# Where the attention ticks stand inside the projection units of a hybrid encoder layer

## The chip, the core and the metric

The kernel runs on one core of a Trainium2 chip. Its engines work side by side, each through its own list of instructions in order: TensorE (PE, matmuls; its weight loads are shown as PEld), VectorE (DVE), ScalarE (ACT), GpSimd (POOL) and SyncE (SP, which issues most DMAs). They wait for each other by semaphores. The metric is the time of one launch on the device in microseconds, as the median of several runs.

## The reference

One encoder layer is applied to two groups of tokens with shared weights: a prompt of 512 tokens and a sample of 256, both 1024 wide, in fp32. Cut to what matters:

```
h = rmsnorm(x, g_mix)
z = h @ w_in                      # 1024 -> q,k,v of branch A and B, and two gates
ya = axial_gqa(qa, ka, va) @ w_a_out            # 8 query heads, 2 key heads
yb = dilated_attention(qb, kb, vb) @ w_b_out    # 3 groups of 4 heads: windows 128, 512, 2048, dilations 1, 4, 16
x = x + (sigmoid(ga) * ya + sigmoid(gb) * yb) @ w_out
h = rmsnorm(x, g_mlp)
x = x + square(relu(h @ w_up)) @ w_down
y = rmsnorm(x, g_final)
```

## The kernel before

The 768 tokens lie in six tiles of 128 rows (four of the prompt, two of the sample). A product in fp32 is made of three matmuls of split operands (hi x hi, hi x lo, lo x hi; lines 966 to 968). The weights of the projections come in chunks of 128 rows and up to 512 columns, through a ring of 16 slots: a DMA loads a chunk, ScalarE casts its high part (step "hi", line 1271, ring_hi), GpSimd subtracts for the low part (line 883, ring_lo).

**Blocks and units.** A block is a set of 512 columns of a weight matrix; a unit is one block's product for one token tile, accumulated in one of the two banks of unit_ps over its 8 chunks, three matmuls each. The blocks around the change are, in this order: qk0 (queries and keys of group 0 of branch B), v12 (values of groups 1 and 2), qk1 and qk2 (queries and keys of groups 1 and 2). Each has six units. A unit's result is taken out by ScalarE (line 1415 for qk units into tok, line 1421 for v12) and, in qk units, turned by the rotary angles on VectorE (lines 1746 to 1752).

**The order written out by hand.** make_schedule writes one list of steps; each engine runs through it and issues its own part of each step. So every engine meets the steps in the same order. The function unit(name, i, count, rate, cut, between) writes a unit in `rate` parts: after each part but the last it calls attend (or `between`); after the last it writes up to two "hi" steps, casts of later chunks (there are some in the first four units of each of these blocks, and none in the fifth and sixth). After the unit, rotated_unit puts the step turn_qk of an older unit of queries and keys, usually the one two units before.

**Attention as ticks.** Attention is cut into attention units (branch A: one head and one query tile; "band": group 0; "class": groups 1 and 2). They are worked on in pairs. Each call of attend advances a counter, the tick i, and writes:

```
            if early:
                steps.append(("scores_pair", i))
            if 0 <= i - 2 < len(units):
                steps.append(("turn_p", i - 2))
            if paired and not early:
                steps.append(("scores_pair", i))
            if paired:
                steps.extend([("softmax", i), ("softmax", i + 1)])
            if 0 <= i - 3 < len(units):
                steps.append(("pv", i - 3))
```

`paired` is true at even ticks. Early is true from the second pair of branch B on. scores_pair computes the scores of units i and i+1 (line 1047 in branch A, 1073 in B) into the two banks of score_ps. softmax is the maximum on VectorE (L1901, or L1924 to L1927), then the exponential on ScalarE (L1531); in branch A the step "divide" then scales the probabilities on VectorE (L1934, L1937). turn_p transposes one unit's probabilities on TensorE (L1086), and ScalarE copies them to probsT (L1543). pv issues matmuls for odd units only, and then for the pair (L1110), with both units' probsT.

**Turns and their banks.** All transpositions (turn_qk L1214, turn_q L1185, turn_p L1086) share the two banks of turn_ps in turn. Turn n waits until the bank of turn n-2 is free:

```
            def wait_bank(eng, sems, n):
                if n >= 2:
                    eng.wait_ge(sems[n % 2], n // 2)
```

The bank is freed by ScalarE's copy for turn_qk (L1509, qkT or qkT_c) and turn_p (L1543), and by VectorE's q_lo (L1647) for turn_q. In a qk unit ScalarE's copy L1415 into tok waits (wait_tok) until the older turn_qk has read that buffer.

After the four blocks come the gates and branch outputs (ga0 to ya1), the output projection (wo0, wo1) and the MLP; they are not touched. A tick that finds no attention unit ready writes nothing and doesn't advance the counter; this happens at tick 68, which needs a transposed tile of qk2 that is there only later.

Of the kernel before, what the change touches and what calls it, by code (L numbers as in the profile page):

```python
# [156 lines left out]
def make_schedule():  # L157
# [25 lines left out]
    def unit(name, i, count, rate=0, cut=2, between=None):  # L183

        need = len(owner) - owner[::-1].index(name)
        cuts(max(0, need - state["cut"]))
        assert state["cut"] >= need
        for j in range(rate - 1):
            steps.append(("part", name, i, sizes[name] * j // rate, sizes[name] * (j + 1) // rate))
            (between or attend)()  # L190
        steps.append(("unit", name, i))

        cuts(cut)
        if i == count - 1:
            finished.add(name)

    def next_unit():

        if branch_a:
            last_keys = branch_a[0][2][0][1] + branch_a[0][2][0][2] - 1  # L200
            return branch_a.pop(0) if ("kva", last_keys) in turned and "scaled" in state else None
        if len(units) % 2:

            return (classes if units[-1][0] in "12" else band).pop(0)
        if classes and ("qk" + classes[0][0], classes[0][1] + 1) in turned:
            return classes.pop(0)
        if band and ("qk0", TILES - 1) in turned:
            return band.pop(0)
        return None

    def prepare():

        while branch_a and len(units) < state["tick"] + 2:
            new = next_unit()
            if new is None:
                return
            units.append(new)
            if new[2][0][0] == 0:
                steps.append(("turn_q", new[1]))

    def attend(count=1):


        for _ in range(count):

            for entry in list(fresh):
                entry[1] += 1
                if entry[1] > 2:
                    turned.add(entry[0])
                    fresh.remove(entry)  # L230
            i = state["tick"]
            prepare()
            if len(units) == state["tick"] and (branch_a or band or classes):
                new = next_unit()
                if new is None:
                    return
                units.append(new)
                if new[0] != "A":
                    units.append(next_unit())
            paired = i < len(units) and i % 2 == 0  # L240
            early = paired and i and units[i - 1][0] != "A"
# [10 lines that stand above are left out]
            if paired and units[i][0] == "A":  # L252
                steps.extend([("divide", i), ("divide", i + 1)])
            state["tick"] += 1
# [3 lines left out]
    def turn_next():  # L258
        b, t = waiting.pop(0)
        steps.append(("turn_qk", b, t))  # L260
        fresh.append([(b, t), 0])

    def rotated_unit(name, t, rate=0, between=None):

        unit(name, t, TILES, rate, between=between)
        waiting.append((name, t))
        while len(waiting) > 2:
            turn_next()
# [33 lines left out]
    steps.append(("scale_q",))  # L302
    state["scaled"] = True
    attend_late = iter((prepare, lambda: None))
    for name, rate in (("qk0", 3), ("v12", 3), ("qk1", 3), ("qk2", 3)):
        for t in range(TILES):
            if name == "v12":
                unit(name, t, TILES, rate)
                if waiting:
                    turn_next()  # L310
            else:
                rotated_unit(name, t, rate, (lambda: next(attend_late, attend)()) if (name, t) == ("qk0", 0) else None)
            attend(1)

    while band:
        attend(1)
# [57 lines left out]
class Plan:  # L374


    def __init__(self):
        self.blocks, self.units, self.steps = make_schedule()
        self.chunks = [c for _, chunks in self.blocks for c in chunks]
        self.start, self.index, self.size = {}, {}, {}  # L380
        n = 0
        for b, (name, chunks) in enumerate(self.blocks):
            self.start[name], self.index[name], self.size[name] = n, b, len(chunks)
            n += len(chunks)
        self.owner = [b for b, (_, chunks) in enumerate(self.blocks) for _ in chunks]
        self.unit_no, self.turn_no, self.qk_no = {}, {}, {}
        self.split_no = {}
        for s in self.steps:
            if s[0] == "unit":
                self.unit_no[s] = len(self.unit_no)  # L390
            elif s[0] in ("turn_qk", "turn_q", "turn_r", "turn_p", "spread", "turn2"):
                self.turn_no[s] = len(self.turn_no)
                if s[0] == "turn_qk":
                    self.qk_no[s] = len(self.qk_no)
                elif s[0] not in ("turn_p", "turn_r", "spread", "turn2"):
                    self.split_no[s] = len(self.split_no)

        self.landed, self.landed_total = [], [0] * RING
        for n, c in enumerate(self.chunks):
            self.landed_total[n % RING] += 16 * len(c)  # L400
            self.landed.append(self.landed_total[n % RING])
# [1834 lines left out]
```

## Time and profile before

| | |
|---|---|
| time of 3 runs, median | 1090.08 us (1088.72 to 1090.6) |
| the profiled execution's own time | 1089.77 us |
| its span, first to last instruction | 1087.9 us |
| TensorE busy | 1062.8 us (98%) |
| VectorE, ScalarE, GpSimd busy | 663.8, 527.5, 512.6 us |
| mean granted clock of TensorE | 0.997 |

The span is that of one profiled execution; its own time is a little longer, since it holds what lies around the instructions. Busy times are the union of an engine's instructions. Matmuls are pipelined: the shown end of one may lie behind the start of the next, so a step is best read from start to start. The granted clock is a share of the full 2.4 GHz.

### The profile page before, as it was taken

How to read it: one execution, taken by the hardware profiler on the slowest of the kernel's cores; microseconds unless marked ns; L12 is line 12 of the kernel's file. 1: busy time of each engine (PE TensorE's matmuls, PEld its weight loads, DVE VectorE, ACT ScalarE, POOL GpSimd, SP SyncE). 2: the span in 40 equal slices, each digit the busy share in tenths (PEclk: the TensorE clock that was granted, in tenths of full speed). 3: DMA queues.
4: the chain of work that ended last, by engine and by line, in shares of the span. 5: the costliest groups of instructions: out<-in, count | busy, mean ns of one | idle time of the engine just before them, and what ended most of it. 6: DMA issues, size and time to landing. Idle time of an engine off the chain costs nothing.

```text
span 1087.9 us, 16484 instructions
## 1 busy us (share of the span) xinstructions
PE 1062.8 (98%) x5946; PEld 944.4 (87%) x5946; DVE 663.8 (61%) x1046; ACT 527.5 (48%) x1015; POOL 512.6 (47%) x258
## 2 busy tenths in 40 slices
PE   7999999999999999999999899999999999999996
PEld 6877788887889999999888888989898989899895
DVE  6466544655543335321724897877868687787776
ACT  6626555555665312221405753636363654646364
POOL 5422011020203320440914497777687777776773
PEclk9999999999999999999999999999999999999999
DMA  9511020202002211130530231312121121313102
GB/s 301 192 40 39 1 78 1 79 1 79 1 12 68 82 39 46 52 97 4 203 124 1 78 97 59 97 58 76 59 77 59 59 95 39 100 54 96 58 19 116
DMA packets 53494, 77.10 MB, mean 71 GB/s; under 512 B 5696, under 2 KB 32704, under 8 KB 53440
## 3 DMA queue, kind: packets, MB, share of 16 engines
q1 hardware_dynamic: 51216, 72.61, 20.5%
q10 hardware_dynamic: 2224, 3.77, 1.0%
q8 instruction: 34, 0.56, 0.2%
q14 instruction: 20, 0.16, 0.0%
HBM read 73.17 MB, written 3.19 MB: 70 GB/s over the span
## 4 chain that ended last, share of the span: by engine, by line
PE 93%; DVE 4%; issue 2%; ACT 1%; DMA 0%; DVEq 0%; SPq 0%; ACTq 0%
PE unit_ps L966 13%; PE unit_ps L968 12%; PE unit_ps L967 12%; PE score_ps L1137 4%; PE score_ps L1136 4%; PE score_ps L1134 4%; PE out_ps L1110 3%; PE turn_ps L1086 3%; PE out_ps L1167 3%; PE out_ps L1169 3%; PE out_ps L1168 3%; PE turn_ps L1167 2%; PE turn_ps L1168 2%; PE turn_ps L1169 2%; PE unit_ps L1137 2%; PE unit_ps L1136 2%
## 5 line engine op out<-in xcount | busy, mean ns | idle before, releaser
L883 POOL TENSOR_TENSOR ring_lo<-ring_whole,ring_hi 128x512 fp32r<-128x512 f32 x108 | 142.8, 1344 | 365.2 <-ACT ring_hi L1271 365.1
L966 PE MATMUL unit_ps<-ring_hi,act_hi 128*128 128x512 f32 x336 | 144.0, 429 | 1.4 <-DVE act_lo L2145 1.4
L967 PE MATMUL unit_ps<-ring_lo,act_hi 128*128 128x512 f32 x336 | 132.1, 393 | 0.0
L968 PE MATMUL unit_ps<-ring_hi,act_lo 128*128 128x512 f32 x336 | 132.0, 393 | 0.0
L914 POOL TENSOR_TENSOR lo_B<-raw_B,w_hi 128x1024 fp32r<-128x1024 f32 x32 | 92.9, 2903 | 39.9 <-ACT w_hi L1280 31.9
L966 PEld LDWEIGHTS unit_ps<-ring_hi,act_hi 128*128 128x128 f32 x336 | 75.2, 224 | 16.6 <-issue 7.0
L966 PE MATMUL unit_ps<-act_hi,ring_hi 128*128 128x384 f32 x256 | 87.0, 340 | 0.3 <-DVE mix_part L2077 0.2
L968 PE MATMUL unit_ps<-act_hi,ring_lo 128*128 128x384 f32 x256 | 85.7, 335 | 0.0
L967 PE MATMUL unit_ps<-act_lo,ring_hi 128*128 128x384 f32 x256 | 85.6, 334 | 0.0
L968 PEld LDWEIGHTS unit_ps<-ring_hi,act_lo 128*128 128x128 f32 x336 | 75.2, 224 | 9.7
L967 PEld LDWEIGHTS unit_ps<-ring_lo,act_hi 128*128 128x128 f32 x336 | 76.1, 226 | 7.9
L1271 ACT ACTIVATE ring_hi<-ring_whole 128x512 fp32r<-128x512 f32 x108 | 63.7, 624 | 21.0 <-DMA ring_whole<-in_w_in 12.1
L1731 DVE TENSOR_TENSOR gate<-unit_ps,x_rms_row 128x384 f32<-128x384 f32 x32 | 17.8, 557 | 90.7 <-PE unit_ps L968 90.7
L914 POOL TENSOR_TENSOR lo_S<-raw_S,w_hi 128x1024 fp32r<-128x1024 f32 x24 | 68.0, 2844 | 10.7 <-ACT w_hi L1280 10.7
L1280 ACT ACTIVATE w_hi<-raw_A 128x1024 fp32r<-128x1024 f32 x32 | 33.8, 1057 | 80.0 <-PE score_ps L1169 40.8
L1426 ACT ACTIVATE gate<-gate 128x384 f32<-128x384 f32 x32 | 16.8, 525 | 110.0 <-DVE gate L1731 110.0
L914 POOL TENSOR_TENSOR lo_T<-raw_T,w_hi 128x1024 fp32r<-128x1024 f32 x24 | 57.7, 2404 | 20.6 <-ACT w_hi L1280 20.6
L1136 PE MATMUL score_ps<-a_lo_T,w_hi 128*128 128x384 f32 x192 | 64.5, 336 | 0.0
L914 POOL TENSOR_TENSOR lo_A<-raw_A,w_hi 128x1024 fp32r<-128x1024 f32 x18 | 45.5, 2529 | 40.1 <-ACT w_hi L1280 40.1
L1134 PE MATMUL score_ps<-a_hi_T,w_hi 128*128 128x384 f32 x192 | 64.1, 334 | 0.0
L1543 ACT ACTIVATE probsT<-turn_ps 128x512 f32<-128x512 f32 (+2 forms) x72 | 40.1, 559 | 33.2 <-PE turn_ps L1086 33.1
L1901 DVE TENSOR_REDUCE neg_max<-score_ps 128x1 f32<-128x512 f32 (+1 forms) x40 | 27.5, 686 | 41.3 <-PE score_ps L1047 41.3
(309 smaller groups left out, 2980.9 us busy)
## 6 DMA issues: line engine op xcount, KB each, us to landing
raw_A<-in_w_up SPq DMA_DIRECT2D x32, 512.0 KB, 4.5
raw_B<-in_w_down SPq DMA_DIRECT2D x32, 512.0 KB, 3.3
ring_whole<-in_w_in SPq DMA_DIRECT2D x48, 256.0 KB, 4.7
ring_whole<-in_w_in SPq DMA_DIRECT2D x64, 128.0 KB, 3.0
ring_whole<-in_w_out SPq DMA_DIRECT2D x16, 256.0 KB, 3.9
xT<-in_x_turned SPq DMA_DIRECT2D x16, 192.0 KB, 4.0
x_in<-in_x_prompt SPq DMA_DIRECT2D x4, 512.0 KB, 7.6
ring_whole<-in_w_a_out SPq DMA_DIRECT2D x16, 128.0 KB, 2.8
```

Source lines behind the costliest of these rows:

```text
L883: pool.tensor_tensor(ring_lo[:, slot, :], ring_whole[:, slot, :], ring_hi[:, slot, :].bitcast(F32), ALU.subtract).then_inc(lo_cut, 1)
L914: pool.tensor_tensor(w_lo[home][:, :], w_raw[home][:, :], w_hi[W_HI_SLOT[m]][:, :].bitcast(F32), ALU.subtract).then_inc(w_ready, 1)
L966: pe.matmul(out, sta[0], mov[0], start=first, stop=False)
L967: pe.matmul(out, sta[0], mov[1], start=False, stop=False)
L968: return pe.matmul(out, sta[1], mov[0], start=False, stop=last)
L1134: pe.matmul(out, whi[:, k, cols], a_hi[b][:, k, :], start=start and k == 0, stop=False, skip_group_check=True)
L1136: pe.matmul(out, whi[:, k, cols], a_lo[b][:, k, :], start=False, stop=False, skip_group_check=True)
L1137: last = pe.matmul(out, wlo[:, k, cols], a_hi[b][:, k, :], start=False, stop=k == 3, skip_group_check=True)
L1167: pe.matmul(out, uhi, whi[:, q, :], start=start and q == 0, stop=False, skip_group_check=True)
L1168: pe.matmul(out, uhi, wlo[:, q, :], start=False, stop=False, skip_group_check=True)
L1169: last = pe.matmul(out, ulo, whi[:, q, :], start=False, stop=q == 1, skip_group_check=True)
L1271: act.activation(ring_hi[:, slot, :], ring_whole[:, slot, :], ACT.Copy).then_inc(hi_cut, 1)
```

## The change

The units of qk0, v12, qk1 and qk2 are written in two parts rather than three, so one tick stands in the middle of a unit; and behind each unit (and behind its turn_qk) attend is called for two ticks rather than one. The very first unit, qk0 of tile 0, has a `between` of its own that yields prepare first and a function that does nothing second; with two parts it is called once only.

```
-    for name, rate in (("qk0", 3), ("v12", 3), ("qk1", 3), ("qk2", 3)):
+    for name, rate in (("qk0", 2), ("v12", 2), ("qk1", 2), ("qk2", 2)):
         for t in range(TILES):
             if name == "v12":
                 unit(name, t, TILES, rate)
                 if waiting:
                     turn_next()
             else:
                 rotated_unit(name, t, rate, (lambda: next(attend_late, attend)()) if (name, t) == ("qk0", 0) else None)
-            attend(1)
+            attend(2)
```

## Rows read from the trace of the kernel before

**Rows 1.** Windows: the stage's busy time by engine, PEclk, DMA share, GB/s
```profile
78.00:324.00 246.00, 243.61 (x1621) 201.28 (x1619) 132.91 (x365) 139.60 (x352) 40.45 (x32) 1.00 0.11 35
```

**Rows 2.** Waits of TensorE, 70 to 340: us in total, times, longest
```profile
PE turn_ps L1086 <- ACT qkT L1509: 1.4, 2, 0.9
PE turn_ps L1086 <- DVE probs L1937: 0.9, 1, 0.9
```

**Rows 3.** Timeline of TensorE: start, length, instruction; a turn_p and a pv inside units
```profile
207.85 0.60 PE L1086 MATMUL turn_ps<-ident,probs 128*128 128x128 f32 x4
...
208.65 0.40 PE L967 MATMUL unit_ps<-ring_lo,act_hi 128*128 128x512 f32 x1
208.89 0.40 PE L968 MATMUL unit_ps<-ring_hi,act_lo 128*128 128x512 f32 x1
...
211.97 1.09 PE L1110 MATMUL out_ps<-probsT,v_a 128*64 128x128 f32 x16
...
213.45 0.39 PE L967 MATMUL unit_ps<-ring_lo,act_hi 128*128 128x512 f32 x1
```

**Rows 4.** Timeline of TensorE: a pv with a transposition behind it
```profile
330.19 1.09 PE L1110 MATMUL out_ps<-probsT,v_b 128*64 128x128 f32 x16
331.21 0.66 PE L1214 MATMUL turn_ps<-ident,tok 128*128 128x128 f32 x4
```

**Rows 5.** Timeline of TensorE and ScalarE: end of unit qk0,3
```profile
112.90 0.60 PE L1214 MATMUL turn_ps<-ident,tok 128*128 128x128 f32 x4
113.33 0.60 PE L1086 MATMUL turn_ps<-ident,probs 128*128 128x128 f32 x4
...
115.85 0.63 PE L1086 MATMUL turn_ps<-ident,probs 128*128 128x128 f32 x4 [0.53 <-ACT qkT L1509]
...
115.12 0.59 ACT L1509 ACTIVATE qkT<-turn_ps 128x512 f32<-128x512 f32 x1
```

**Rows 6.** Timeline: end of unit v12,1
```profile
157.97 0.60 PE L1214 MATMUL turn_ps<-ident,tok 128*128 128x128 f32 x4
...
159.79 0.59 ACT L1509 ACTIVATE qkT<-turn_ps 128x512 f32<-128x512 f32 x1
```

**Rows 7.** Timeline: end of unit qk0,5
```profile
136.49 0.63 PE L1086 MATMUL turn_ps<-ident,probs 128*128 128x128 f32 x4 [0.87 <-ACT qkT L1509]
...
137.07 0.68 DVE L1647 TENSOR_TENSOR q_lo<-turn_ps,q_hi 128x512 fp32r<-128x512 f32 x1
```

**Rows 8.** Timeline of TensorE and ScalarE: end of unit qk1,3
```profile
242.16 0.60 PE L1214 MATMUL turn_ps<-ident,tok 128*128 128x128 f32 x4
...
244.31 0.92 PE L1073 MATMUL score_ps<-qkT 64*128 64x384 f32 x4
245.16 0.55 PE L1086 MATMUL turn_ps<-ident,probs 128*128 128x128 f32 x3
...
244.37 0.59 ACT L1509 ACTIVATE qkT_c<-turn_ps 128x512 f32<-128x512 f32 x1
```

**Rows 9.** Timeline: end of unit qk1,1, which has no turn_qk
```profile
222.11 0.60 PE L1086 MATMUL turn_ps<-ident,probs 128*128 128x128 f32 x4
...
223.83 0.59 ACT L1543 ACTIVATE probsT<-turn_ps 128x512 f32<-128x512 f32 x1
```

**Rows 10.** Timeline: unit qk2,2's turn_qk, and a copy behind class exponentials
```profile
292.85 0.60 PE L1214 MATMUL turn_ps<-ident,tok 128*128 128x128 f32 x4
...
300.41 0.36 ACT L1543 ACTIVATE probsT<-turn_ps 128x256 f32<-128x256 f32 x1
```

**Rows 11.** Timeline row of a long wait after wo1, and windows (columns as in rows 1)
```profile
611.86 0.63 PE L1201 MATMUL turn_ps<-ident,xn 128*128 128x128 f32 x4 [2.17 <-DVE a_lo_B L1647]
...
135.00:139.00 4.00, 3.13 (x20) 2.69 (x18) 1.73 (x5) 2.15 (x4) 0.00 (x0) 1.00 0.67 192
...
613.30:616.70 3.40, 3.40 (x13) 3.40 (x12) 2.87 (x5) 3.38 (x6) 1.28 (x2) 0.50 0.00 0
616.70:620.00 3.30, 3.30 (x21) 3.30 (x20) 1.74 (x2) 3.30 (x5) 0.40 (x1) 1.00 0.00 0
```

More of the change, by code:

```diff
@@ L304, in make_schedule @@
     attend_late = iter((prepare, lambda: None))
-    for name, rate in (("qk0", 3), ("v12", 3), ("qk1", 3), ("qk2", 3)):
+    for name, rate in (("qk0", 2), ("v12", 2), ("qk1", 2), ("qk2", 2)):
         for t in range(TILES):
@@ L312, in make_schedule @@
                 rotated_unit(name, t, rate, (lambda: next(attend_late, attend)()) if (name, t) == ("qk0", 0) else None)
-            attend(1)
+            attend(2)
     while band:
```

## The prediction, made before the change was run

> **What bounds the kernel now.** I read the stage's row first, then the waits, then the timeline of the engines. In the stage that the change touches (units qk0, v12, qk1, qk2) TensorE is busy 243.61 of 246 us, VectorE and ScalarE a little over half of it [rows 1]; and the waits of TensorE in it come to 2.3 us in three places [rows 2]. So the stage lasts as long as TensorE's instruction list, plus whatever that list has to wait for. A change of order can do two things here: make the list itself shorter, by fewer switches between unit and attention, or make TensorE wait for ScalarE or VectorE, whose results it now finds finished.
>
> **The new order.** Every unit still has 8 chunks and three ticks; only the third tick's place moves. Before, a unit ran 2 chunks, tick, 3 chunks, tick, 3 chunks, transposition of an older unit (turn_qk), tick. After, it runs 4 chunks, tick, 4 chunks, turn_qk, tick, tick. The first unit gets one tick more (it had one, now two, the second empty), so the numbering becomes: unit k (0 to 23) has tick 3k-1 in its middle and 3k and 3k+1 at its end. A tick i always transposes the probabilities of attention unit i-2; an even tick also issues two units' scores and one product with V (pv). So the units alternate. *Even k*: turn_qk, turn_p, scores, pv, turn_p. *Odd k*: turn_qk, turn_p, turn_p, scores, pv (from unit qk1,3 on the scores stand ahead of the second turn_p). The lists of attention units, of turn_q and of casts keep their order, since all of them go by ticks; no DMA is added or moved against the units whose end releases it. In the last unit both plans lack the transposed tiles for tick 68, so eleven units of either kind count.
>
> **What it saves.** A turn_p alone inside a unit takes 0.80 us from its start to the unit's second matmul; of that one matmul's step is 0.24 [rows 3]. Two transpositions in a row follow each other after 0.43 [rows 5]. A turn_p that stands ahead of another one in place of the unit so saves 0.80 - 0.24 - 0.43 = 0.13. From the start of pv to the unit's second matmul it is 1.48, and pv followed by a transposition takes 1.02 [rows 3, 4]: 1.48 - 0.24 - 1.02 = 0.22. Eleven odd units give 11 x 0.13 = 1.4, eleven even ones 11 x 0.22 = 2.4: together 3.8 us. The low bound is nothing saved. The Trainium skill (TensorE: Matmul & The Clock Gate, Part 2) says that the drain of one matmul overlaps the fill of the next; by that rule the order of instructions would cost nothing and the saving would be 0, so the net loss would be 12.4 rather than 8.6. The rows differ, since the step after a switch is longer than 0.24, and I go by them.
>
> **What it adds: three turns on two banks.** All transpositions take the two turn_ps banks in turn, and a turn waits until ScalarE has copied the one before the last. At an odd unit's end the second turn_p is the third turn, and needs the bank of turn_qk. ScalarE's list runs in order: the unit's own copy (which in a qk unit waits for turn_qk itself), two casts of ring chunks (in the first four units of a block), and only then the copy that frees the bank. Unit qk0,3 shows it in the trace: turn_qk starts at 112.90, its copy ends at 115.12 + 0.59 = 115.71, and the third turn starts at 115.85, 0.15 later [rows 5]. Before, two chunks stood between and hid most of it. With T for the start of turn_qk the bank is free at T + 2.95 in a qk unit with casts; in v12,1 the copy ends at 160.38, so T + 2.56 [rows 6]; without casts I take T + 1.90, from like rows of qk1,5. Behind the waiting turn stand the scores, pv and the whole next unit; and VectorE's and ScalarE's softmax of those scores.
>
> *Attention A, third turn at T + 0.87 (two times 0.43):* qk0,3 waits 2.95 - 0.87 = 2.08. It waited 0.69 before (its idle time of 0.53 and the 0.16 by which a matmul's shown end passes the next one's start [rows 3, 5]), so 1.39 are new. v12,1 waits 2.56 - 0.87 = 1.69, less some 0.16 that it waits now: 1.53. Sum 2.9.
>
> *qk0,5:* here a turn_q stands between, and its bank is freed by VectorE's q_lo, which ends at 137.07 + 0.68 = 137.75; the last turn_p comes 0.43 after the one at 136.49 and would wait from 136.92 to 137.90 [rows 7]: 1.0.
>
> *Bands and classes, scores ahead:* in qk1,3 the copy ends at 244.96, T + 2.80 again; the third turn comes after two turns and scores of 0.85, at about T + 1.6 [rows 8], and waits 1.3. The same for qk2,1; qk2,3, with scores of 1.1, waits 1.0; qk1,5, without casts, 0.1. Sum 3.7.
>
> *No turn_qk (qk0,1, v12,3, qk1,1):* banks are free, but pv now follows in the same stop the turn_p whose copy it needs. In qk1,1 that copy ends at 223.83 + 0.59 = 224.42, T + 2.31 [rows 9]; pv would come after two turns and scores, some 1.6 after T as the third turn does in qk1,3, and waits until T + 2.46: 0.85. The other two, from like rows, 0.8 and 0.7. Sum 2.35.
>
> *Even units:* the third turn comes only after scores and pv, at T + 2.5 to T + 2.9, against T + 2.95: 0.15, 0.4 and 0.4 in qk0,2, qk1,2 and qk2,2. After class scores ScalarE has eight exponentials before it copies the new last turn_p: in qk2,2 that copy starts at 300.41, T + 7.56 [rows 10], about when the next pv (after 4 chunks of 0.7, scores and a turn) wants it: 0.8 over three units. Sum 1.75.
>
> *Start:* the first turn_p waits 0.9 now for its softmax [rows 2]; four chunks stand ahead of it in place of five, one chunk being three steps of 0.24: 0.7.
>
> The rest of the softmax stays hidden: from scores to the second unit's probabilities takes some 4.4 us, and the shortest way back is scores, pv, four chunks and a turn, over 5 us. If that cover went, each of the twenty-two stops would wait for the difference.
>
> **The sum.** 2.9 + 1.0 + 3.7 + 2.35 + 1.75 + 0.7 = 12.4 of new waits, less 3.8: +8.6 us. Nothing after the stage takes it back: its waits are for results of the same order, and the loads there are released by ends of units. The profiled execution took 1089.77 (span 1087.9), so 1098.4, which is 0.8% over the median of 1090.08; the two stand 0.03% apart.
>
> **The rivals.**
>
> *The waits don't come (faster).* If the bank of turn_qk were free when the third turn asks, only the saving would be left: 1089.8 - 3.8 = 1086.0. For it speaks that the trace has just 1.4 us of this wait in all [rows 2]; against it that the two chunks which hide it go, and that the copy's time is set by the casts ahead of it, not by the order of ticks. It decides from the point where the waits at the ends come to less than 3.8 in all, under a third of my sum. Chance 0.09.
>
> *Only the waits that the trace already knows come.* Those of attention A with turn_qk, qk0,5 and the start: 2.9 + 1.0 + 0.7 - 3.8 = +0.8, so 1090.6. For it: bands and classes put scores between the turns, and I place their third turns from single rows. Against: the same copy, just as late, in qk1,3 [rows 8]. Chance 0.09.
>
> *The clock falls after the longer waits.* At 611.86 a turn ends a wait of 2.17 us, and shortly after it the granted clock is 0.50, the 1.2 GHz level: 13 matmuls in the 3.40 us from 613.3, against 21 in the 3.30 after it [rows 11]. That stretch cost 3.40 - 13 x 3.30/21 = 1.4 us. The waits of 1.3 to 2.1 us in qk0,3, v12,1, qk1,3, qk2,1 and at the start might each bring one: 5 x 1.4 = 7, so 1105.4. Against it: around the wait of 0.87 in the stage the clock stays at 1.00 [rows 11], and only one of the five is about as long as the one at 611.86. The Trainium skill (TensorE: Matmul & The Clock Gate, on HAM oscillation and on depth-cycling of the PSUM queue) warns of just this, of idle gaps between groups of matmuls that bring the clock down; here the one stretch at 0.50 agrees, and the shorter gaps don't. Chance 0.17.
>
> **How the numbers follow.** My forecast has 0.65: 1098.4, between about 1094 and 1102 for errors of a few tenths in a dozen places and for a saving between 0 and 5. With most of the clock's case and part of the small one the range becomes 1091.5 to 1105. The measurement can tell 0.2% (2.2 us). Slower by more than that: 0.65 + 0.17 + 0.01 = 0.83; within it: 0.08; faster: 0.09.
>
> **What would show it.** The waits of turn_ps L1086 for ScalarE's qkT copy L1509 rise from 1.4 us in two places to some 7 to 9 in about ten; a new wait of pv L1110 for probsT L1543 has some 3 us; q_lo L1647 appears with about 1. The stage's TensorE idle time rises accordingly and its span by 8 to 9 us, and stages after it keep their lengths. Steps of 0.43 between turns and of 1.02 from pv to a turn would confirm the saving. I am wrong if the third turns start with no idle time ahead of them, or if probabilities (VectorE L1937 or ScalarE L1531) become what turns wait for, or if the clock row of the stage falls under 1.00.

## The result and the profile after

| | before | after |
|---|---|---|
| median | 1089.59 us (4 runs) | 1102.97 us (4 runs, 1100.77 to 1103.23) |
| ratio, 95% interval | | 1.0118 [1.0102, 1.0134] |
| the profiled execution's own time | 1089.77 us | 1102.84 us |
| its span | 1087.9 us | 1101.0 us |
| mean granted clock | 0.997 | 0.995 |

The change makes the kernel 13.4 us slower. The forecast was 8.6 us slower, 1098.4 us. The measured time lies within the stated range (1091.5 to 1105) and 1 us above the forecast's own span (1094 to 1102).

The windows view of the changed kernel (columns as in [rows 1]) shows the longer stage, and then the only stretch in it at half clock, with a like stretch behind it:

```profile
78.00:337.00 259.00, 245.09 (x1626) 202.85 (x1624) 136.06 (x365) 138.71 (x353) 40.23 (x32) 0.99 0.11 34
119.80:123.10 3.30, 3.30 (x21) 2.73 (x20) 2.77 (x9) 1.67 (x4) 0.00 (x1) 0.50 0.00 0
123.20:126.50 3.30, 3.30 (x18) 2.72 (x17) 0.15 (x1) 0.60 (x1) 0.00 (x0) 1.00 0.00 0
```

TensorE is busy 245.09 of 259 us, so 13.9 us are idle; before it was 2.4 of 246 [rows 1]. The work is nearly the same (1626 matmuls in this count against 1621), so most of the loss is idle time. Its waits, from 70 to 345 us (us in total, times, longest):

```profile
PE turn_ps L1086 <- ACT qkT L1509: 4.3, 3, 1.9
PE turn_ps L1086 <- ACT qkT_c L1509: 4.0, 5, 1.3
PE out_ps L1110 <- issue: 1.8, 3, 0.7
PE turn_ps L1086 <- DVE probs L1937: 1.6, 1, 1.6
PE turn_ps L1086 <- DVE q_lo L1647: 1.5, 2, 0.8
PE out_ps L1110 <- ACT probsT L1543: 0.5, 1, 0.5
```

[Rows 2] had two lines here. 8.3 us now go to turns that wait for ScalarE's copies of turn_qk, in eight places; pv waits 2.3 us in four; turns wait 1.5 us for q_lo and 1.6 us for the first softmax. Where "issue" is named, it is ScalarE's probsT copy too: in one of the three, ScalarE makes the two copies of the stop from 189.05 to 190.12, and pv starts at 189.73, when the first of them is done.

The end of unit qk0,3 (timeline of TensorE) is the place to read the mechanism, beside [rows 5]:

```profile
111.52 1.09 PE L1110 MATMUL out_ps<-probsT,v_a 128*64 128x128 f32 x16
112.55 0.50 PE L966 MATMUL unit_ps<-ring_hi,act_hi 128*128 128x512 f32 x1
112.88 0.39 PE L967 MATMUL unit_ps<-ring_lo,act_hi 128*128 128x512 f32 x1
113.11 0.40 PE L968 MATMUL unit_ps<-ring_hi,act_lo 128*128 128x512 f32 x1
113.34 0.40 PE L966 MATMUL unit_ps<-ring_hi,act_hi 128*128 128x512 f32 x1
...
115.42 0.60 PE L1214 MATMUL turn_ps<-ident,tok 128*128 128x128 f32 x4
115.86 0.60 PE L1086 MATMUL turn_ps<-ident,probs 128*128 128x128 f32 x4
118.36 0.63 PE L1086 MATMUL turn_ps<-ident,probs 128*128 128x128 f32 x4 [1.91 <-ACT qkT L1509]
...
119.83 1.97 PE L1110 MATMUL out_ps<-probsT,v_a 128*64 128x128 f32 x16
121.73 0.80 PE L966 MATMUL unit_ps<-ring_hi,act_hi 128*128 128x512 f32 x1
...
122.75 0.59 PE L968 MATMUL unit_ps<-ring_hi,act_lo 128*128 128x512 f32 x1
123.17 0.39 PE L966 MATMUL unit_ps<-ring_hi,act_hi 128*128 128x512 f32 x1
```

And ScalarE's timeline there:

```profile
116.12 0.58 ACT L1415 ACTIVATE tok<-unit_ps,x_rms 128x384 f32<-128x384 f32 x1 [1.87 <-PE turn_ps L1214]
116.59 1.14 ACT L1271 ACTIVATE ring_hi<-ring_whole 128x512 fp32r<-128x512 f32 x2
117.63 0.58 ACT L1509 ACTIVATE qkT<-turn_ps 128x512 f32<-128x512 f32 x1
```

The second turn follows the first by 0.44, the third follows the second by 2.50 us. From turn_qk's start at 115.42 the third turn begins after 2.94 us; the prediction's T + 2.95 stands in these rows, and so does its list: the unit's own copy, two casts of 1.14 us together, and only then the copy that frees the bank. Behind that wait the clock falls in this execution. From pv's start at 119.83 four instructions take until 123.17, 3.34 us; the same four take 1.82 from 111.52 to 113.34. That is 1.5 us for the half-clock stretch.

**The account.** Between the first copies of units qk0,0 and qk2,5 on ScalarE lie 241.44 us before and 253.62 us after: +12.2. I summed the steps of TensorE over this stretch from start to start, each against the same pair of instructions where nothing waits: waits of 3.2 us before and 16.0 after, so 12.8 new; 1.5 for the clock; and what is left, 12.2 - 12.8 - 1.5, is -2.1: the switches saved. The other 0.9 us of the span's 13.1 lie ahead of the stage and behind it; the first copy of qk0,0 alone stands at 82.4 to 84.2 us in the eleven profiles of this study.

### The profile page after: what moved, and what is told of

Same layout as the page of the kernel before. It is cut to its first block, busy times and chain, and to the rows that moved or that the text cites. A ratio compares the mean times of both kernels' runs of the same rounds, so it can differ in the third digit from the quotient of the medians.

```text
span 1101.0 us, 16484 instructions
## 1 busy us (share of the span) xinstructions
PE 1064.3 (97%) x5946; PEld 946.1 (86%) x5946; DVE 663.7 (60%) x1046; ACT 526.3 (48%) x1015; POOL 511.3 (46%) x258
## 3 DMA queue, kind: packets, MB, share of 16 engines
HBM read 73.17 MB, written 3.19 MB: 69 GB/s over the span
## 4 chain that ended last, share of the span: by engine, by line
PE 89%; DVE 4%; ACT 3%; issue 3%; POOL 2%; DMA 0%; DVEq 0%; SPq 0%; ACTq 0%; POOLq 0%
PE unit_ps L966 13%; PE unit_ps L968 12%; PE unit_ps L967 12%; PE score_ps L1137 4%; PE score_ps L1136 4%; PE score_ps L1134 4%; PE out_ps L1110 3%; PE turn_ps L1086 3%; PE out_ps L1167 3%; PE out_ps L1169 3%; PE out_ps L1168 3%; PE turn_ps L1167 2%; PE turn_ps L1168 2%; PE turn_ps L1169 2%; PE unit_ps L1137 2%
## 5 line engine op out<-in xcount | busy, mean ns | idle before, releaser
L966 PE MATMUL unit_ps<-ring_hi,act_hi 128*128 128x512 f32 x336 | 140.8, 419 | 1.4 <-DVE act_lo L2145 1.4
L1086 PE MATMUL turn_ps<-ident,probs 128*128 128x128 f32 x264 | 41.3, 278 | 11.4 <-ACT qkT L1509 4.3
```

The source lines that it names most:

```text
L966: pe.matmul(out, sta[0], mov[0], start=first, stop=False)
L1086: last = pe.transpose(turn_ps[n % 2][:, b * P:(b + 1) * P], probs[:, u % P_BUFS, b * P:(b + 1) * P], ident[:, :])
```

## The experiments

**Theory 1** is that of the prediction: turns at the end of a unit wait for banks of turn_ps which ScalarE frees late, since the casts stand ahead of the copy in its list. **Theory 2**, the rival: two ticks at one place bring the softmax of a pair too late for its next use, on VectorE and ScalarE, and the waits at the banks only show that those engines are behind. The expectation of e1 also names a **theory 3**: that the loss is the half clock alone. Every kernel was timed beside the kernel before on the same chip (medians 1089.46 to 1089.64).

### e1: the casts behind the end ticks

```
-        unit(name, t, TILES, rate, between=between)
+        unit(name, t, TILES, rate, cut=0, between=between)
...
-                unit(name, t, TILES, rate)
+                unit(name, t, TILES, rate, cut=0)
...
             attend(2)
+            cuts(2 if t < TILES - 1 else 0)
```

> The changed kernel with one thing moved: the two casts of ring chunks that ScalarE issued right after a unit now stand behind the unit's last two ticks. If the loss is the wait for a turn bank (theory 1: ScalarE frees the bank of turn_qk only after its two casts), the bank comes free about 1.05 us earlier at each end with casts: the waits at the third turns fall from 2.07, 1.68, 1.45, 1.34 and 0.90 us to about 1.0, 0.7, 0.4, 0.3 and 0, the waits of pv for probsT in qk0,1, v12,3 and qk1,1 (0.6 to 0.8 each) go, some 7.8 us in all, and the half-clock stretch after the longest wait with them: about 1094. If the loss is the softmax, which comes back to TensorE too late when two ticks stand together (theory 2), the casts matter little: 1101 to 1104. If it is the clock alone (theory 3), 1101.

Measured: 1090.62 us (1089.39 to 1091.33), ratio 1.0009 [1.0, 1.0019]. The waits of TensorE, as above:

```profile
PE turn_ps L1087 <- ACT qkT L1510: 2.2, 3, 0.9
PE turn_ps L1087 <- DVE q_lo L1648: 0.8, 1, 0.8
PE turn_ps L1087 <- DVE probs L1938: 0.5, 1, 0.5
PE turn_ps L1087 <- ACT qkT_c L1510: 0.5, 2, 0.2
PE out_ps L1111 <- issue: 0.2, 1, 0.2
```

13.7 us of waits became 4.2, by moving two casts of some 0.57 us each past two ticks. The ticks stand where they stood, so the mere order of ticks isn't the loss; nor is theory 3, since 12.4 us came back and the half-clock stretch cost 1.5. Theory 2 isn't out by this run alone, since the exponentials stand behind the casts in ScalarE's list too; e3 and e4 decide on it. The run gained more than I expected: the waits of pv went too (2.3 to 0.2), the first softmax's wait fell from 1.6 to 0.5, and one of the two for q_lo is gone. No half-clock stretch follows qk0,3.

### e2: turn_qk in the middle of the unit

```
+    def older_turn():
+        if len(waiting) > 1 or (waiting and "v12" in finished_or_open):
+            turn_next()
+            fresh[-1][1] = -1
+        attend()
...
+            unit(name, t, TILES, rate, between=(lambda: next(attend_late)()) if (name, t) == ("qk0", 0) else older_turn)
+            if name != "v12":
+                waiting.append((name, t))
             attend(2)
```

> The changed kernel with turn_qk of the older unit moved from the unit's end to its middle, ahead of the tick there; casts and ticks stay. Theory 1 (banks): at the ends no third turn is left except in qk0,5, so turns no longer wait for qkT; but pv now meets the copy of its turn_p behind the casts at all eight odd ends that have casts, 0.6 to 0.85 us each: about 4 us less waiting, and no half-clock stretch, 1097 to 1098. Theory 2 (softmax late): turn_qk no longer stands between scores and the next turn_p, so a little more waiting, 1103 to 1105.

Measured: 1095.64 us (1093.92 to 1097.05), ratio 1.0053 [1.0037, 1.007], 1.4 us below the lower of theory 1's numbers. The largest of its 9.9 us of waits:

```profile
PE out_ps L1119 <- issue: 3.8, 7, 0.8
PE turn_ps L1095 <- DVE q_lo L1656: 1.8, 1, 1.8
PE turn_ps L1095 <- DVE probs L1946: 1.6, 1, 1.6
PE turn_ps L1095 <- ACT probsT L1552: 1.4, 3, 0.6
```

With only two turns at the end, no turn waits for a qkT copy any more: 8.3 us became none. But the casts still stand ahead of the probsT copies, and pv waits for those. So the cost needs both: three turns on two banks, and casts ahead of the copies. Taking out the third turn alone gave back 7.3 of the 13.4 us, moving the casts alone (e1) 12.4.

### e3 and e4: the end ticks apart in odd, or in even units

e3 cuts the odd units in three parts, of 4, 2 and 2 chunks, so that one of the two end ticks comes 2 chunks ahead of the end; e4 does it in the even units. The first tick stays where the change puts it.

```
+            apart = t % 2 == 1 and (name, t) not in (("qk0", 0), ("qk0", 1))
+            rate, at = (3, (0, 4, 6, 8)) if apart else (2, None)
...
-            attend(2)
+            attend(1 if apart else 2)
```

> The changed kernel with the two end ticks taken apart in the odd units alone (from qk0,3 on): 4 chunks, tick, 2 chunks, tick, 2 chunks, turn_qk, tick. Even units keep their doubled stop. Theory 1: the waits of the odd ends go (2.07, 0.94, 1.68, 0.64, 0.80, 1.45, 0.2, 1.34, 0.90: 10 us) and the half-clock stretch with them, and some 0.8 us of saved switches is given back: about 1092. Theory 2 or a loss spread evenly over all doubled stops: about half of the loss is left, 1096 to 1097.

> The counterpart: the end ticks taken apart in the even units alone (from qk0,2 on), odd units keep their doubled stop. Theory 1: the odd waits stay; the even ones (0.38, 0.57, 0.36, perhaps the 0.9 for q_lo) go, and the even units' saved switches of some 1.6 us are given back: 1102 to 1103, no gain. A loss spread evenly over all doubled stops: 1096 to 1097.

Measured: e3 1090.53 us (1089.89 to 1091.25), ratio 1.001 [1.0, 1.002]; e4 1102.69 us (1101.41 to 1104.0), ratio 1.0126 [1.0109, 1.0143]. The largest waits of e3 (4.0 us in all), then of e4 (13.8):

```profile
PE turn_ps L1089 <- DVE probs L1940: 1.6, 1, 1.6
PE turn_ps L1089 <- DVE q_lo L1650: 0.8, 1, 0.8
PE turn_ps L1089 <- ACT qkT_c L1512: 0.6, 2, 0.3
```

```profile
PE turn_ps L1089 <- ACT qkT L1512: 6.2, 4, 1.9
PE turn_ps L1089 <- ACT qkT_c L1512: 3.4, 3, 1.3
```

The loss sits in the odd units, where the order is turn_qk, turn_p, turn_p. In e3 the even units still have both ticks at their end, and it stands 12.4 us below the changed kernel. e4 is no better than the changed kernel, though half of its doubled ticks are gone. By the rule of the ticks the scores of an even stop are needed again 4 chunks later, those of an odd stop 8 chunks later. A softmax that comes late would so show in the even stops first, which e3 keeps; theory 2 falls with this pair.

### e5: e1 and e3 together

The edits of e1 and e3 in one kernel.

> Both cures together: casts behind the ticks, and the end ticks of odd units taken apart (even units keep the doubled stop). By theory 1 the waits left by the second cure shrink too: the first turn_p's wait for its softmax from 1.6 us to 0.5 (as the first cure showed), pv's waits of 0.5 and 0.5 and the 0.6 for qkT_c go; q_lo's 0.8 stays. So some 2.7 us below that kernel's 1090.5: about 1088, a little under the kernel before. If the two cures take away the same waits only: 1090.

Measured: 1086.47 us (1085.7 to 1086.95), ratio 0.9969 [0.9957, 0.9981], faster than both kernels and 1.5 below its expectation. All that is left of the waits of TensorE:

```profile
PE turn_ps L1090 <- DVE probs L1941: 0.5, 1, 0.5
PE out_ps L1114 <- issue: 0.2, 1, 0.2
```

The end of unit qk0,3, from its timeline:

```profile
112.60 0.60 PE L1218 MATMUL turn_ps<-ident,tok 128*128 128x128 f32 x4
...
113.78 0.59 ACT L1513 ACTIVATE qkT<-turn_ps 128x512 f32<-128x512 f32 x1
```

The copy starts 1.18 us after turn_qk, against 2.21 in the changed kernel (115.42 to 117.63): the difference is 1.03 us, the two casts. Its stage takes 238.25 us, 3.19 less than before.

### e6: the kernel before with the casts late

The edits of e1 on the kernel before, with its three parts and `attend(1)`.

> The kernel before (three parts, one tick each) with its two casts behind the unit's last tick. It waits 2.3 us in the stage: 0.9 for the first softmax and 0.53 in qk0,3 stand behind casts and should go, the 0.87 in qk0,5 (no casts there) stays. Theory 1: about 1.5 us less, 1088.0. If casts that come later hold up something else (the copies of the next tick, or the ring): 1089.5 or more.

Measured: 1089.55 us (1086.95 to 1090.16), ratio 0.9993 [0.9984, 1.0002]: no difference that can be told. The stage did get shorter, 240.07 us against 241.44: its waits are 1.5 us in place of 2.3, of which 0.9 in qk0,5 were there before and 0.6 are new, at two pv. The median doesn't show it. In the profiled execution the stage begins 1.55 us later (84.17 against 82.62), and of the eleven executions eight have a mean clock of 0.996 or 0.997 and take 1089.15 to 1090.16; three have 0.998 and take 1086.95 to 1087.96. So e5's gain isn't that of the later casts alone.

### e7: the rows of every unit in line

The price of a switch in [rows 3] needed a test: those rows are from units which read every fourth column of the activations. Here, in the kernel before, all units read their columns in line.

```
-            if name in ("v12", "qk1", "qk2"):
+            if name in ():
```

> The kernel before, with the units of v12, qk1 and qk2 reading 128 neighbouring columns of act_hi and act_lo as weights in place of every fourth (prompt) or every second (sample): branch B's groups 1 and 2 then attend over the wrong tokens, everything else is as it was. It prices the return to a unit after a tick, which takes 0.43 to 0.46 us in tiles 0 to 3 of these blocks and 0.31 to 0.34 in their tiles 4 and 5 and in qk0. If the stride of the weight loads is the reason: 36 returns x 0.12 = 4.3 us, and 12 units x 24 steps of 0.238 that become 0.233, 1.4 us: about 1083.9. If it is not the loads' stride: 1089.5.

Measured: 1084.09 us (1083.73 to 1085.56), ratio 0.9951 [0.9936, 0.9966]. The weight loads of act_hi, grouped by line and form (us in total, mean ns), are these in the kernel before, from 140 to 176 us (every fourth column), 182 to 198 (every second) and 106 to 128 (in line):

```profile
L967 PEld LDWEIGHTS unit_ps<-ring_lo,act_hi 128*128 128x128 f32 x27 | 8.6, 319 | 0.0
...
L967 PEld LDWEIGHTS unit_ps<-ring_lo,act_hi 128*128 128x128 f32 x11 | 2.1, 195 | 0.3
...
L967 PEld LDWEIGHTS unit_ps<-ring_lo,act_hi 128*128 128x128 f32 x17 | 3.2, 189 | 0.4
```

In e7, from 140 to 176 us:

```profile
L967 PEld LDWEIGHTS unit_ps<-ring_lo,act_hi 128*128 128x128 f32 x27 | 5.1, 189 | 0.7
```

And in e7's timeline of TensorE, where a unit goes on after a pv:

```profile
210.96 1.09 PE L1110 MATMUL out_ps<-probsT,v_a 128*64 128x128 f32 x16
211.99 0.50 PE L966 MATMUL unit_ps<-ring_hi,act_hi 128*128 128x512 f32 x1
212.32 0.40 PE L967 MATMUL unit_ps<-ring_lo,act_hi 128*128 128x512 f32 x1
```

319 ns became 189, and the unit's first step after pv fell to 0.33. In [rows 3] pv starts at 211.97 and the second matmul at 213.45, 1.48 later; here from 210.96 to 212.32 it is 1.36. The stage takes 235.71 us against 241.44. By the steps, 4.5 us of this are in the 38 returns to units of every fourth column (441 ns to the second matmul, 319 in e7), and 1.1 in their other steps (237 ns against 231). So without a switch a load of 319 ns costs little; behind a switch it is in the open.

### e8: turn_qk in the middle, casts late

e2 with the edits of e1.

> The changed kernel with both the casts behind the ticks and turn_qk in the unit's middle; all doubled stops kept. Theory 1: pv no longer finds its turn_p's copy behind the casts (3.8 us of waits go), the turns' 1.4 us for probsT mostly too, the first softmax comes 1.1 earlier; the waits for q_lo (1.8 and 0.8) stay: 1095.6 - 6.5 = about 1089, level with the kernel before. If doubled stops cost something besides these waits: 1092 or more.

Measured: 1088.85 us (1086.58 to 1090.02), ratio 0.9991 [0.9982, 1.0]. The largest of its 3.1 us of waits:

```profile
PE turn_ps L1096 <- DVE q_lo L1657: 1.8, 1, 1.8
PE turn_ps L1096 <- ACT probsT L1553: 0.8, 3, 0.3
```

pv's 3.8 us of e2 are gone with the casts out of the way, as theory 1 has it. Not better than e5: some turns still find their bank busy.

### e9: no two ticks at one place

e5 with the even units apart too, which takes the eleven doubled stops of e5 apart and changes nothing else.

```
-            apart = t % 2 == 1 and (name, t) not in (("qk0", 0), ("qk0", 1))
+            apart = (name, t) not in (("qk0", 0), ("qk0", 1))
```

> The fastest kernel so far (1086.5; its stage from the end of the first unit to the end of the last is 238.25 us) with the end ticks taken apart in the even units too, so that no stop is doubled any more except behind the first two units: it prices the saving of a doubled stop by itself. That kernel waits nowhere behind its even stops. If a doubled even stop saves 0.22 us in units that read every fourth column and 0.10 in the others, as the rows of the kernel before have it, ten of them save 1.8 us: stage 240, time 1088.2. If the saving is only what follows from the steps measured in the changed kernel (some 2 us for odd and even together), about 1.2: 1087.7. If order costs nothing: 1086.5.

Measured: 1089.49 us (1087.02 to 1090.15), ratio 0.9995 [0.9986, 1.0004], above all three numbers of the expectation. One wait of 0.9 us came that I hadn't expected, at a turn_p behind a turn_q in qk0,2:

```profile
PE turn_ps L1090 <- ACT qkT L1513: 0.9, 1, 0.9
```

From the two stages: e9's takes 240.00 us, e5's 238.25, so 1.75 more. By the steps, the new wait brings 1.04, and 1.1 of e5's small waits are gone; that leaves 1.8 us for eleven stops, 0.17 each. So in these two traces a doubled stop in an even unit saves time. That the stage comes out at the 240 of the expectation is luck in part: the wait it didn't foresee and the small waits that went cancel out. The medians stand 3.0 us apart (on two chips), the two profiled executions 1.1 (1087.52 and 1086.44; e9's has no half-clock stretch after the stage, e5's has one): seven of e9's eleven executions have a mean clock of 0.996 or 0.997 and 1089.4 to 1090.15 us, the other four 0.998 and 1087.02 to 1087.79.

## Why the prediction was right, and where it was off

**The new waits** were 12.4 in the prediction and 12.8 us in the steps of the trace. The parts that were counted came to 11.9; that the sums agree so well owes 0.9 to waits that were not seen. By its parts:

| part | predicted | measured |
|---|---|---|
| third turn in qk0,3 and v12,1 | 2.9 | 2.9 (waits of 2.07 and 1.69, less what was there) |
| qk0,5, q_lo | 1.0 | 0.9 |
| qk1,3, qk2,1, qk2,3, qk1,5 | 3.7 | 3.7 (1.35, 1.34, 0.91, 0.09) |
| pv without a turn_qk | 2.35 | 2.1 (0.80, 0.66, 0.60) |
| even units | 1.75 | 1.7 |
| start | 0.7 | 0.7 (1.75 against 1.07) |
| turn_p in the middle of qk0,3 | not seen | 0.7 (0.91 against 0.25) |
| two small ones in qk1,1 and qk2,1 | not seen | 0.2 |

The right answer came from counting positions: which turn of a stop needs which bank, and when ScalarE's list comes to the copy. e1, e3 and e5 show that cause. Against the rival "only the waits that the trace already knows" speak the bands and classes, with 3.7 us; "the waits don't come" is what e5 brings about by other edits.

**The wait that was missed.** In qk0,2 a turn_q stands between the end's turns, and the next turn_p but one, in the middle of qk0,3, needs its bank; VectorE's q_lo frees it. Three views of the changed kernel, TensorE, VectorE and GpSimd:

```profile
110.07 0.63 PE L1086 MATMUL turn_ps<-ident,probs 128*128 128x128 f32 x4 [0.75 <-DVE q_lo L1647]
```

```profile
105.71 1.20 DVE L1902 SCALAR_TENSOR_TENSOR neg_max<-neg_max,q_scale 128x1 f32<-128x1 f32 x1
...
109.24 0.68 DVE L1647 TENSOR_TENSOR q_lo<-turn_ps,q_hi 128x512 fp32r<-128x512 f32 x1
```

```profile
104.39 2.51 POOL L883 TENSOR_TENSOR ring_lo<-ring_whole,ring_hi 128x512 fp32r<-128x512 f32 x2 [7.53 <-ACT ring_hi L1271]
```

And VectorE and GpSimd in the kernel before:

```profile
103.87 1.20 DVE L1902 SCALAR_TENSOR_TENSOR neg_max<-neg_max,q_scale 128x1 f32<-128x1 f32 x1
```

```profile
102.54 2.52 POOL L883 TENSOR_TENSOR ring_lo<-ring_whole,ring_hi 128x512 fp32r<-128x512 f32 x2 [6.72 <-ACT ring_hi L1271]
```

q_lo ends at 109.92 and the turn begins at 110.07. Ahead of it on VectorE a 128x1 instruction, which elsewhere takes 0.16 us, takes 1.20 and ends at 106.91; GpSimd's two subtractions end at 106.90. e3, with the same order there, has both the wait (0.8) and a length of 1.20; e1 casts later, GpSimd begins at 107.97 only, the instruction takes 0.16 there, and the wait is gone. But the hold is not new. The kernel before has it too, and there the turn waited 0.25 for q_lo. In both, q_lo ends as long after the start of the stop's scores (6.46 us from 101.63 before, 6.44 from 103.48 after). What the change moved is the turn: without the wait it would come 5.7 us after the scores, and before 6.4, since the middle tick stands 4 chunks behind the stop in place of 5. The prediction says that only the third tick's place moves, and counts the missing chunk at the start alone; it followed the turns to the end of a stop and not to the next one, and it never looked at GpSimd. That the wait would be gone without the hold of 1.04 us is read from these rows and e1; no run moved GpSimd alone.

**The saving was too large: 3.8 predicted, 2.1 us measured.** The step that failed is the price of a switch taken from [rows 3] for all units. Its 0.44 and 0.46 at the return belong to units that read every fourth column; the others return in 0.31 to 0.34 (112.55 to 112.88 above). With those, 0.13 becomes 0 for an odd unit and 0.22 becomes 0.09 for an even one. Six of the eleven of either kind read every fourth column: 6 x 0.13 + 6 x 0.22 + 5 x 0.09 = 2.6; the other 0.5 stays open. The steps that stand in place of a return held: 0.43 to 0.44 from turn to turn and 1.02 to 1.03 from pv to a turn, where nothing waits. e7 shows the cause of the two prices, e9 that the even stops' share is real. That the saving would be 0, as the prediction drew it from the Trainium skill (TensorE: Matmul & The Clock Gate, Part 2), is not borne out either.

**The clock.** By the number alone this rival did better: 1102.97 lies 2.4 us from its 1105.4 and 4.6 from the forecast. The terms tell the two apart. The rival asked for five stretches at half clock; the profile has one, behind the longest wait of 1.91 us, and it cost 1.5. The waits of 1.5, 1.3, 1.3 and 1.6 us were followed by none. Nor does a wait of 1.91 us bring one each time. e4 has the same wait at the same place:

```profile
118.82 0.63 PE L1089 MATMUL turn_ps<-ident,probs 128*128 128x128 f32 x4 [1.91 <-ACT qkT L1512]
```

There the granted clock stays at 1.00 (118 to 123.6 us), and so it does behind the second wait of this length, at 107.34. One of the four executions of the changed kernel has a mean clock of 0.998, not 0.995, and takes 1100.77 us, 2.3 less than the mean of the others. So the 1.5 us belong to the profiled execution, and the new waits of 12.8 us don't rest on it.

The sum by measured terms is 12.8 + 1.5 - 2.1 = 12.2 in the stage. Against 8.6 that is 1.7 from the saving, 1.5 from the clock and 0.4 from the waits; another 0.9 lies outside the stage. Of the signs named in advance, the waits came: L1086's for L1509 have 8.3 us in eight places (7 to 9 in about ten), pv's 2.3 in four (some 3), those for q_lo 1.5 in two (about 1). The stage grew by 12.2 us, not by 8 to 9. And one sign of being wrong came as well: the clock row of the stage fell from 1.00 to 0.99, by the one stretch.

## What to carry to other kernels

When several kinds of transposition share two banks, write down for each stop which turn needs which bank, and where the copy that frees it stands in the other engine's list: work of 1 us ahead of that copy can cost over 10 us in all. Before undoing a reorder that loses, ask which half of it loses: here the doubled stops of the even units paid, those of the odd units didn't, and the casts stood in the wrong place. Take the price of a switch from the same kind of unit to which it is applied.

## What the runs showed of the hardware

**Weight loads depend on the step between columns.** Loads of 128 fp32 columns take 319 ns at a step of 4 (16 bytes), 195 at 2 and 189 at 1. The Trainium skill (SBUF — State Buffer, Specifications (TRN2)) says that SBUF has lines of 16 bytes and wants two hits or more in a line for its full bandwidth. That agrees: a step of 4 has one hit in a line, a step of 2 has two. e7 puts what it costs this kernel at 5.5 us (1089.64 to 1084.09).

**VectorE held by GpSimd.** In the changed kernel the 128x1 instruction that ended with GpSimd's subtractions reads and writes only SBUF; within the same 2.51 us a maximum over score_ps, on VectorE too, kept its 0.68 us. The Trainium skill (SBUF — State Buffer, Terms) says that VectorE and GpSimd share a pair of ports, taken exclusively for a whole instruction; the row agrees for this one, and it wasn't tried by itself.

**The clock differs between executions.** In e6, e8 and e9 the executions fall into two groups by their mean clock, some 2 us apart; in the kernel before they don't (1088.5 to 1091.3 us at 0.997, 1088.8 to 1090.6 at 0.998). The profiles that lack the half-clock stretch after the stage (e7, e8, e9) take some 1.3 us less from there on, though all of them have the wait of 2.17 us which in the other eight, as in [rows 11], stands beside such a stretch. So the length of a wait doesn't decide alone, and what does stays open. It also bounds what a median of this kernel can tell: e6 is 1.4 us shorter in its stage, and its time doesn't show it.
